# A first chunk of products behind block-by-block modulation, and the order of the loads before it

**Trace summary.** One profiled execution on the slowest core, in us unless ns is written; L12 is line 12 of the kernel. 1 busy time (PEld: TensorE's weight loads), 2 busy tenths in 40 slices (PEclk: granted clock), 3 DMA queues, 4 the chain that ended last, 5 costly groups with the idle time before them and its releaser, 6 DMA issues.

```text
span 1035.4 us, 18493 instructions
## 1 busy us (share of the span) xinstructions
PE 986.8 (95%) x6099; PEld 785.6 (76%) x6100; DVE 692.5 (67%) x1130; ACT 442.1 (43%) x869; POOL 212.0 (20%) x240
## 2 busy tenths in 40 slices
PE   6899999989999999999979999987999999999996
PEld 3799998989999897799956677665666666656665
DVE  3544888157598943459976554778677776766778
ACT  3444222254322235679961222213545454544534
POOL 3030000000000000214670000002343434334414
PEclk9999999999999999999999999999999999989999
DMA  9953433313334222142363323186679797979566
GB/s 363 343 214 123 145 137 143 123 62 122 122 129 150 110 83 93 42 133 63 81 207 140 110 115 122 71 323 236 218 219 332 225 324 237 340 219 329 135 166 281
DMA packets 58299, 184.54 MB, mean 178 GB/s; under 512 B 7781, under 2 KB 20711, under 8 KB 52103
## 3 DMA queue, kind: packets, MB, share of 16 engines
q1 hardware_dynamic: 48920, 151.02, 40.3%
q0 software_dynamic: 7632, 27.79, 11.2%
q10 hardware_dynamic: 1696, 5.10, 1.3%
HBM read 149.73 MB, written 34.16 MB: 178 GB/s over the span
## 4 chain that ended last, share of the span: by engine, by line
PE 78%; DVE 7%; DMA 6%; ACT 4%; issue 3%; POOL 2%; ACTq 0%; POOLq 0%; SPq 0%; DVEq 0%
PE psum L1442 37%; PE psum L1375 26%; PE psum L1419 5%; DMA RW<-h_scratch,idxc 3%; PE psum L1715 2%; PE psum L1299 1%; DMA RB<-in_w_exp 1%; DMA acc_scratch<-RE,idxsc 1%; PE psum L1315 1%; PE psum L1390 1%; PE psum L1607 1%; DMA gvec<-in_gvec 1%; ACT RA L1178 1%; PE psum L1557 1%; PE psum L1304 1%
## 5 line engine op out<-in xcount | busy, mean ns | idle before, releaser
L1375 PE MATMUL psum<-input_parts,weight_parts 128*128 128x320 f32 x1824 | 279.8, 311 | 2.9 <-DVE input_parts L1856 2.9
L1375 PEld LDWEIGHTS psum<-input_parts,weight_parts 128*128 128x128 f32 x1824 | 267.7, 188 | 11.6 <-issue 6.5
L979 ACT ACTIVATE weight_parts<-RW 128x1024 fp32r<-128x1024 f32 x46 | 48.7, 1058 | 213.3 <-PE psum L1375 167.9
L1442 PE MATMUL psum<-RB,RW 128*128 x270 | 124.6, 609 | 4.3 <-ACT heads_weight L1226 2.9
L1442 PE MATMUL psum<-expert_parts,row_of_slot 128*128 128x512 f32 x377 | 123.6, 395 | 2.2 <-DVE slot_parts L2403 1.1
L1863 DVE TENSOR_TENSOR weight_parts<-RW,weight_parts 128x1024 fp32r<-128x1024 f32 x46 | 56.3, 1225 | 103.1 <-ACT weight_parts L979 103.0
L1442 PEld LDWEIGHTS psum<-RB,RW 128*128 128x128 f32 x270 | 50.6, 196 | 59.5 <-issue 59.5
L1442 PEld LDWEIGHTS psum<-expert_parts,row_of_slot 128*128 128x128 f32 x377 | 70.7, 188 | 24.8 <-issue 10.4
L787 POOL TENSOR_TENSOR RE<-RE,RA 2x2304 f32<-2x2304 f32 (+1 forms) x2 | 9.0, 4523 | 337.3 <-DMA RA<-in_b_ada 337.2
L1442 PE MATMUL psum<-expert_parts,heads_weight 128*128 128x512 f32 x162 | 65.5, 458 | 0.0
L2422 DVE TENSOR_TENSOR expert_parts<-RB,expert_parts 128x1024 fp32r<-128x1024 f32 x54 | 63.7, 1221 | 1.4 <-ACT expert_parts L1247 0.9
(11 more groups left out here) (396 smaller groups left out, 1750.9 us busy)
## 6 DMA issues: line engine op xcount, KB each, us to landing
RB<-in_w_exp SPq DMA_DIRECT2D x48, 1024.0 KB, 9.0
RW<-in_w_in SPq DMA_DIRECT2D x46, 512.0 KB, 4.1
RW<-in_w_ada SPq DMA_DIRECT2D x34, 512.0 KB, 3.4
RA<-in_w_ada SPq DMA_DIRECT2D x10, 512.0 KB, 14.3
RW<-gm_scratch SPq DMA_DIRECT2D x20, 256.0 KB, 3.4
h_scratch<-RE SPq DMA_DIRECT2D x10, 512.0 KB, 2.7
acc_scratch<-RA SPq DMA_DIRECT2D x10, 512.0 KB, 3.6
RB<-acc_scratch SPq DMA_DIRECT2D x10, 512.0 KB, 8.2
```

Source lines behind the costliest of these rows:

```text
L979: nc.scalar.activation(spl[:, r, 0], raw[:, r], ACT.Copy).then_inc(whi_ok, 1)
L1375: last = nc.tensor.matmul(psum[:, 2 * r + g, 0:GW], spl[:, r, wv, k], hT[:, xv, k, g * GW:(g + 1) * GW], start=(k == 0 and wv == 0 and xv ...
L1442: return nc.tensor.matmul(out, lhsT, rhs, start=start, stop=stop, **kw_)
```

**Old kernel.**

| | us |
|---|---|
| median of 3 runs | 1035.8 |
| lowest and highest | 1033.95, 1035.85 |
| the profiled execution: its time | 1037.43 |
| the profiled execution: span of the core | 1035.4 |
| TensorE busy in the span | 986.8 (95%) |
| VectorE, ScalarE, GpSimd busy | 692.5, 442.1, 212.0 |

**Task.**

```python
mod = (jax.nn.silu(cvec) @ w_ada + b_ada)[..., None, :]
sh1, sc1, ga1, sh2, sc2, ga2 = jnp.split(mod, N_MOD, axis=-1)
h = rmsnorm(x, g1) * (1.0 + sc1) + sh1
p = h @ w_in
```

**Change tried.**

- The 16 column blocks become eight pairs, pair k being shift and scale of block k. Their new homes in SBUF are `RW`, `RC` and, for ten of them, the part of `RB` where the second half's inputs come to lie. Before, ten were in `RA`, under the transposed inputs.
- SP loads the five input tiles first (context tiles first), then pair 0, w_in 0, pairs 1 to 7. Before it loads the second half's tiles, it waits for all 16 products of `first_ada`.
- TensorE does, for each k: the 16 matmuls of pair k, the transposes of block k, the columns of pair k, and the six products of block k - 1. The second half keeps its order.
- ScalarE squares tile 0, does the silu, squares the rest; in `evac_half` each block has its own row copy, and the high part of w_in 0 stands behind the first of these copies.
- VectorE norms in plain order; each block has two operations of `modulation` ahead of its split; the low part of w_in 0 stands between `modulation(0)` and the first split.
- Counts waited for elsewhere follow (`ada_ev` + 4, `mod_ok` 16 in place of 6), and GpSimd's roots take the tiles in plain order. These lines are left out below.

```diff
-    INPUT_ORDER = (2, 3, 4, 0, 1, 5, 6, 7, 8, 9)
-    ADA_ORDER = (0, 1, 2, 3, 8, 9, 10, 11, 4, 5, 6, 7, 12, 13, 14, 15)
-    ADA_HOME = ((RW, 2), (RW, 3), (RA, 0), (RA, 1), (RA, 2), (RA, 5), (RA, 6), (RA, 7),
-                (RA, 3), (RA, 4), (RA, 8), (RA, 9), (RC, 0), (RC, 1), (RC, 2), (RC, 3))
-
-    ADA_LANDED = (0, 0, 1, 1, 2, 2, 3, 4, 5, 5, 6, 6, 7, 7, 8, 9)
+    ADA_HOME = [(RW, 2 * D), (RW, 3 * D)] + [(RC, i * D) for i in range(4)] + [(RB, NSLOT * HT + i * D) for i in range(ADA_FIRST - 6)]
...
     def ada_raw(q):
-        reg, i = ADA_HOME[q]
-        return reg[:, i * D:(i + 1) * D].rearrange("p (k n) -> p k n", k=KD)
+        reg, at = ADA_HOME[q]
+        return reg[:, at:at + D].rearrange("p (k n) -> p k n", k=KD)
...
-        for q in range(ADA_FIRST):
-            if q == ADA_FIRST // 2:
+        for t in range(HTILES):
+            src = a["x_prompt"][t * P:(t + 1) * P] if t < PT_TILES else a["x_sample"][(t - PT_TILES) * P:(t - PT_TILES + 1) * P]
+            sp.dma_start(xtile(t), src).then_inc(x_in[t], 16)
+        for k in range(KD):
+            for kind in range(2):
+                sp.dma_start(ada_raw(2 * k + kind), a["w_ada"][KD * kind + k]).then_inc(ada_in[k], 16)
+            if k == 0:
                 sp.dma_start(raw[:, 0], a["w_in"][0]).then_inc(raw_full[0], 16)
-            if q < HTILES:
-                t = (PT_TILES + q) % HTILES
-                src = a["x_prompt"][t * P:(t + 1) * P] if t < PT_TILES else a["x_sample"][(t - PT_TILES) * P:(t - PT_TILES + 1) * P]
-                sp.dma_start(xtile(t), src).then_inc(x_in[t], 16)
-            sp.dma_start(ada_raw(q), a["w_ada"][ADA_ORDER[q]]).then_inc(ada_in[ADA_LANDED[q]], 16)
...
                 load_proj(2, 0, 2, 1)
+                sp.wait_ge(ada_used, ADA_FIRST)
                 for t in range(HTILES, NT):
                     sp.dma_start(xtile(t), a["x_sample"][(t - PT_TILES) * P:(t - PT_TILES + 1) * P, :]).then_inc(x_in[t], 16)
...
-        for q, t in enumerate(INPUT_ORDER):
-
-            gp.wait_ge(ss_ok, q + 1)
+        for t in range(NT):
+
+            gp.wait_ge(ss_ok, t + 1)
...
-        act.wait_ge(cols_ok, 1)
-        nc.scalar.activation(silc[:, :, :], colv[:, C_CTX:C_G1].rearrange("p (s k) -> p k s", s=2), ACT.Silu)\
-            .then_inc(silc_ok, 1)
...
-        def first_rows(i):
-            act.wait_ge(ada_used, 4 * (i + 1))
-            c = ADA_ORDER[4 * i] * P
-            nc.scalar.activation(row1[:, c:c + 512], psum[:, 2 + i % 2, :], ACT.Copy).then_inc(ada_ev, 1)
-
-        for t in range(PT_TILES, HTILES):
+        def first_rows(k):
+            act.wait_ge(ada_used, 2 * (k + 1))
+            rows = row1[:, 2 * k * P:2 * (k + 1) * P]
+            nc.scalar.activation(rows, psum[:, 2 + k % 2, 0:2 * P], ACT.Copy).then_inc(ada_ev, 1)
+
+        squares_of_input(0)
+        act.wait_ge(cols_ok, 1)
+        nc.scalar.activation(silc[:, :, :], colv[:, C_CTX:C_G1].rearrange("p (s k) -> p k s", s=2), ACT.Silu)\
+            .then_inc(silc_ok, 1)
+        for t in range(1, HTILES):
             squares_of_input(t)
-        first_rows(0)
-        for t in range(PT_TILES):
-            squares_of_input(t)
-        first_rows(1)
...
             for k in range(KD):
                 g = h * KD + k
-                if h == 0 and k == 0:
-                    act.wait_ge(mod_ok, 3)
-                if h == 0 and k in (2, 3):
+                if h == 0:
                     first_rows(k)
-                if h == 0 and k == KD // 2:
-                    act.wait_ge(mod_ok, 6)
+                    if k == 0:
+                        high(0, 16, None)
+                    act.wait_ge(mod_ok, 2 * (k + 1))
                 act.wait_ge(tr_ps, g + 1)
                 if g >= 2:
                     act.wait_ge(hT_ok, 2 * (g - 1))
...
-        high(0, 16, None)
         for h in range(2):
             n0 = h * NCH
             evac_half(h)
...
-        def first_ada(i, filler=0):
-            if i >= 2:
-                pe.wait_ge(ada_ev, i - 1)
-            for j in range(4):
-                q = 4 * i + j
-                pe.wait_ge(ada_in[ADA_LANDED[q]], 16 * ADA_LANDED.count(ADA_LANDED[q]))
-                for k in range(KD):
-                    g = 32 * (k % 4)
-                    last = nc.tensor.matmul(psum[g:g + 2, 2 + i % 2, j * P:(j + 1) * P], silc[:, k, :], ada_raw(q)[:, k],
-                                            start=(k < 4), stop=(k >= 4))
+        def first_ada(k, filler=0):
+            if k >= 2:
+                pe.wait_ge(ada_ev, k - 1)
+            pe.wait_ge(ada_in[k], 32)
+            for kind in range(2):
+                for c in range(KD):
+                    g = 32 * (c % 4)
+                    last = nc.tensor.matmul(psum[g:g + 2, 2 + k % 2, kind * P:(kind + 1) * P], silc[:, c, :], ada_raw(2 * k + kind)[:, c],
+                                            start=(c < 4), stop=(c >= 4))
                 last.then_inc(ada_used, 1)
                 warm(filler)
...
-        def mod_columns(i, bank):
-            pe.wait_ge(ada_ev, i + 1)
-            for m in ADA_ORDER[4 * i:4 * i + 4]:
-                last = nc.tensor.matmul(psum[:, bank, 2 * m:2 * m + 2], row1[:, m * P:(m + 1) * P], gsel, start=True, stop=True)
+        def mod_columns(k):
+            pe.wait_ge(ada_ev, k + 1)
+            for q in (2 * k, 2 * k + 1):
+                last = nc.tensor.matmul(psum[:, 2 + k % 2, 2 * P + 2 * q:2 * P + 2 * q + 2], row1[:, q * P:(q + 1) * P], gsel,
+                                        start=True, stop=True)
             last.then_inc(cols_ps, 1)
...
         positions(0, HTILES - PT_TILES)
         pe.wait_ge(silc_ok, 1)
         pe.wait_ge(wcol_ok, 2)
-        first_ada(0)
-        mod_columns(0, 0)
-        first_ada(1, WARM)
-        mod_columns(1, 0)

...
-            def chunk(r, split, ev, first=False):
-
+            def block(r, k):
+                for wv, xv in ((0, 0), (0, 1), (1, 0)):
+                    for g in range(2):
+                        last = nc.tensor.matmul(psum[:, 2 * r + g, 0:GW], spl[:, r, wv, k],
+                                                hT[:, xv, k, g * GW:(g + 1) * GW],
+                                                start=(k == 0 and wv == 0 and xv == 0),
+                                                stop=(k == KD - 1 and wv == 1))
+                return last
+
+            def chunk(r, split, ev):
                 pe.wait_ge(wlo_ok, split)
                 if ev is not None:
                     pe.wait_ge(cm_ev, ev)
                 for k in range(KD):
-                    if first:
-                        if h == 0 and k in (1, 2):
-                            first_ada(1 + k)
-                        if h == 0 and k == 3:
-                            mod_columns(2, 2)
-                            mod_columns(3, 2)
-                        if k + 2 < KD:
-                            input_transposes(k + 2)
-                        pe.wait_ge(hT_ok, 2 * (KD * h + k + 1))
-                    for wv, xv in ((0, 0), (0, 1), (1, 0)):
-                        for g in range(2):
-                            last = nc.tensor.matmul(psum[:, 2 * r + g, 0:GW], spl[:, r, wv, k],
-                                                    hT[:, xv, k, g * GW:(g + 1) * GW],
-                                                    start=(k == 0 and wv == 0 and xv == 0),
-                                                    stop=(k == KD - 1 and wv == 1))
+                    last = block(r, k)
                 last.then_inc(cm_ps, 1)

-            input_transposes(0)
-            input_transposes(1)
-            chunk(n0 % 2, n0 + 1, evacuated(n0 - 1) if h else None, True)
+            def first_block(k):
+                pe.wait_ge(hT_ok, 2 * (KD * h + k + 1))
+                last = block(n0 % 2, k)
+                if k == KD - 1:
+                    last.then_inc(cm_ps, 1)
+
+            if h == 0:
+                for k in range(KD):
+                    first_ada(k, WARM if k < 2 else 0)
+                    input_transposes(k)
+                    mod_columns(k)
+                    if k == 1:
+                        pe.wait_ge(wlo_ok, 1)
+                    if k >= 1:
+                        first_block(k - 1)
+                first_block(KD - 1)
+            else:
+                input_transposes(0)
+                input_transposes(1)
+                pe.wait_ge(wlo_ok, n0 + 1)
+                pe.wait_ge(cm_ev, evacuated(n0 - 1))
+                for k in range(KD):
+                    if k + 2 < KD:
+                        input_transposes(k + 2)
+                    first_block(k)
...
         def norm(t):
-            dve.wait_ge(rstd_ok, 2 * (INPUT_ORDER.index(t) + 1))
+            dve.wait_ge(rstd_ok, 2 * (t + 1))
             nc.vector.tensor_scalar(xntile(t), xtile(t), ss[:, 2, t:t + 1], None, ALU.mult).then_inc(xn_ok, 1)

         for t in range(PT_TILES, HTILES):
             add_pos(t)
-        for t in INPUT_ORDER[0:HTILES]:
```

(32 more changed lines are left out.)

18 lines of the change are left out of this document (9 added, 9 removed).

**Predicted.** It took TensorE's chain to bound the kernel, with w_in 3's landing gating chunk 3. First chunk 0 plus late w_in 3 2.8 gave +2.8 us on the 1035.8 median: 1038.6 us, range 1035.5 to 1042.5.

**After the run.** The edit hardly moved the run time (+0.49%).

The changed kernel takes 1043.47 us (median of 11 runs, 1038.19 to 1046.07); the kernel before, run beside it, 1037.13 (11 runs, 1033.95 to 1043.32). The ratio is 1.0049, with an interval of 1.0028 to 1.0071: slower by 5.1 us, by 2.9 to 7.4. The profiled execution of the changed kernel took 1040.43 us, its span is 1038.5.

What follows compares the result with a forecast made beforehand.

Steps and rivals of the forecast that it cites:

- a stall with the clock unchanged: Ahead of chunk 3: late w_in 3 idles TensorE 2.1 to 5 us, no clock fall; the forecast branch, chance 0.47.
- Transposes 0 at 19.5: Prologue: the first block's transposes start at 19.5 us instead of 24.8, behind the last root and one norm.
- 3.0 us a block: Prologue loop: pair, transposes, columns and six products, tied to evacuation and split, take 6.0 us for two blocks.
- The first chunk ends 0.4 us earlier: End of prologue: last six products run 44.9 to 45.9, so chunk 1 starts at 46.0; 1 us of doubt each way.
- First tile at 40.8: Second half's loads: SyncE issues the first input tile at 40.8 us, behind the 16th modulation product, instead of 27.
- Landing restarts 3.4 later, 19.9 - 0.6 us of service, w_in 3 at 62.2: DMA queue: landings restart at 42.9 instead of 39.5, same bytes follow; w_in 3 lands 2.8 us later than 59.4.
- Cover of 0.1 us, part ready 1.95 behind the landing: Ahead of chunk 3: scalar's part is ready at 64.15, with 0.1 us to spare before; chunk 3 starts at 65.0.
- The sum, 0 + 2.8: Whole kernel: 0 for the first chunk, its 0.4 hidden, plus 2.8 us for late w_in 3.
- the clock falls: Rival: idle TensorE drops to half clock at chunk 3, taken as 1.7 us, 1040.3; chance 0.19 together with a late loop.
- Full rate: Rival: loads move at full rate, w_in 3 lands between 58.2 and 61.5, time 1035.4 to 1037.8; chance 0.28.
- Faster by the loop: Rival: prologue blocks take 2.5 us, first chunk ends 3 us earlier, time 1033; chance 0.06.
- The change doesn't do what it says: Rival: pairs land late and DMA sets the prologue loop; ruled out at 2.66 a pair against 3.0 a block; no chance given.

Runs made afterwards that it cites:

- e1_home: Changed kernel with other homes for the pairs, so the second half's loads wait for nothing but the queue; 1039.78 us against 1036.99 for before, ratio 1.0020.
- e2_late_loads: Kernel before with one added wait: the second half's loads stand behind the first half's last transposes; 1045.02 us against 1036.99, ratio 1.0071.
- e9_w3_first: Changed kernel with w_in 3 loaded between the second half's five tiles and their ten position rows; 1040.67 us against 1035.69 for before, ratio 1.0043.
- e3_fill: Changed kernel with 16 short matmuls in each of two prologue waits of TensorE; 1041.2 us against 1036.99 for before, ratio 1.0035.
- again_after: Changed kernel once more, unchanged, one execution for a second profile; 1044.49 us, span 1042.1.
- e7_ahead: Changed kernel with the next pair and its transposes ahead of the previous block's products on TensorE; one execution, 1045.16 us.
- e4_no_rows: Changed kernel without the second half's ten position-row loads and the wait for them; only first 65 us read, 16.0 us from first tile's issue to w_in 3's split.
- e6_home_fill_ahead: Changed kernel with other homes for the pairs, short matmuls in two waits, and next pair and transposes ahead of previous block's products; 1033.62 us against 1037.56, ratio 0.9955.
- e5_home_fill: Changed kernel with other homes for the pairs and short matmuls in two prologue waits; 1034.0 us against 1037.56 for before, ratio 0.9974.
- again_before: Kernel before once more, unchanged, one execution for a second profile (the repeat); 1036.5 us, span 1034.7.
- e8_wait16: Kernel before with the changed kernel's wait for the 16th modulation product ahead of the second half's loads; one execution, 1031.87 us.

**Why the prediction came out as it did.**

The forecast was slower, at +2.8 us, with 0.66 for slower; measured is +5.1 (2.9 to 7.4). In absolute terms the changed kernel's 1043.47 is above the range of 1035.5 to 1042.5; that range was reckoned from 1035.8 for the kernel before, which ran at 1037.13 beside it, and 5.1 us on top of 1035.8 would be inside. The direction and the mechanism were right: the gain of the early transposes is eaten by the loop, the load of the second half's tiles hangs on the 16th modulation product, the queue runs dry, w_in 3 is late, and TensorE's slot waits for it. e1_home (no wait: no stall), e2_late_loads (the delay alone: 8.0) and e9_w3_first (the delay without w_in 3 behind it: no stall) show each link. The sizes were too small. That 5.1 is inside owes something to luck: the traces of the first half lose 8.0 and 6.9, and the branch that was given the most weight, a stall with the clock unchanged (0.47), is not the one that came.

**Transposes 0 at 19.5**: 19.43. **3.0 us a block**: 3.13. "The first chunk ends 0.4 us earlier" was wrong, it ends 1.35 later: e3_fill, without half clock, starts the last block at 45.70, so 0.9 of the 1.35 goes with the clock and 0.4 is the loop's. Against the 44.9 predicted, 45.70 is 0.8 late, six steps that each took 0.13 more than I had.

**First tile at 40.8**: 42.57. Pair 2 started at 25.80 instead of 24.7 (half clock from 20.5 to 24), and five steps cost 0.13 more each: 1.1 + 0.65. "DMA idle from about 38 to 42": 18, 8 and 45 GB/s in the three windows from 38 to 44.

**Landing restarts 3.4 later, 19.9 - 0.6 us of service, w_in 3 at 62.2**: 65.94. This is the first term that was mis-sized. From the first tile's issue to w_in 3 I had 21.4 us; it took 23.4. The first tile landed 3.7 after issue instead of 3.4; the rest is the step "I count 0.6 us less of slow rate". There is more of it, not less: the stores now end before the last position rows, and those run at 216 to 268 GB/s from 58 to 64, next to nothing else. The bound for all loads at the slow rate gave 65.1, and even that was passed because the start was 1.8 late as well. With 1.8 for the start, 0.3 for the latency and 1.6 for the rate, 62.2 becomes 65.9. The rate's part varies: from the first tile's issue to w_in 3 it is 23.4 here, but 22.1 in again_after, 22.2 in e3_fill and 24.1 in e7_ahead.

**Cover of 0.1 us, part ready 1.95 behind the landing**: the 1.95 is right: 65.94 + 1.95 = 67.89, slot at 67.99. The cover is right for an execution that begins like the first profile. "Each microsecond by which w_in 3 lands later is a microsecond of TensorE" is not true of every execution: in the repeat the cover is 3.9, and e2_late_loads loses 6.5 for 10.4. One profile could not show this. Chunk 3 was predicted at 65.0 and started at 69.11 (the half clock is in the slot too).

**The sum, 0 + 2.8**: 6.5 + 1.5. The 1.5 are the rival "the clock falls", which I had at 0.19 with the late loop and priced at 1.7; it happened behind the stall, and also behind the two waits of 2.0 us, one of which I had named ("a similar fall could come between some 17 and 19.5") and not put into the sum. The clock is the second term that was mis-sized: it stood at nothing in the sum and took 1.5 behind the stall. For that rival the Trainium skill ("TensorE: Matmul & The Clock Gate", section "What's actually happening") says that idleness puts the array at half clock and activity brings it back; the windows agree, 0.50 behind the wait at 44.6 and 1.00 with fillers in it. Not every wait of that length does it, as the last section shows.

**The other rivals.** *Full rate*: w_in 3 did not land by 61.5; e4_no_rows speaks against its condition, that the rows are not what is slow. *Faster by the loop*: it "decides from about 2.6 us a block". 2.89 was reached by e7_ahead and gave 0.3, because the queue was still late. Once the queue was early and the waits were filled (e6_home_fill_ahead), 2.91 was enough for a gain. *The change doesn't do what it says*: it does, pairs are there in time.

**What stays open.** The lag of a single trace and the timed medians do not agree term by term. After, e3_fill, e1_home and e5_home_fill have lags of 8.0, 6.0, 2.9 and 0.95 and differences of 5.1, 3.6, 2.1 and -2.7 us. Most of these would fit if a typical execution of before begins like the repeat, 3 us later than its first profile; the repeat shows that this start exists, but not how often. e9_w3_first, with 2.7 and 4.5, doesn't fit even then.

The start may also be what the fillers change. Of the ten profiled executions without fillers four began slowly (again_before, e2_late_loads, again_after, e4_no_rows), of the three with fillers (e3_fill, e5_home_fill, e6_home_fill_ahead) none. If fillers make the quick start certain, part of the gain of e5_home_fill and e6_home_fill_ahead has nothing to do with the new order, and the kernel before would have it too. Three executions are too few to say so, and that kernel was not run.

**What to carry to other kernels.**

A wait put into a queue cost nothing while the transfers ahead of it kept DMA busy until it was over (e8_wait16, one execution); once the queue runs dry, everything behind the wait is late by the dry time plus a fresh latency, and what pays is the one transfer whose cover is used up, here one weight block behind ten slow broadcasts. Look for that transfer before moving loads, and ask whether the new home of a buffer is what forces the wait: another home took it away (e1_home). Finer interleaving makes short waits of TensorE, and those can cost twice, by the wait and by the clock behind it; a few idle products in them took the lag from 8.0 to 6.0, and from 2.9 to 0.95, in the traces. And profile both kernels more than once before calling a cover used up: here it was 0.1 us in one execution and 3.9 in the next.

**What the runs showed of the hardware.**

**Two microseconds of idleness were enough for half clock in some places and not in others.** TensorE waited 2.04 us before 19.43 and 2.02 before 46.62 in after; the granted clock was 0.62 and 0.52 from 20 to 24 and 0.50 from 48 to 50. With the second wait cut to 0.17 by products (e3_fill) it stayed at 1.00; with 1.74 (e7_ahead) it stayed at 1.00 too. Later in the kernel a longer wait did nothing. In after:

```profile
537.20 7.13 PE L1444 MATMUL psum<-RS,RB 128*128 128x512 f32 x16 [2.38 <-DVE RE L2135]
```

```profile
538.00:540.00 2.00, 2.00 (x6) 0.88 (x5) 0.64 (x1) 0.20 (x1) 1.84 (x3) 1.00 1.00 401
```

The same products of e7_ahead, behind a wait of 2.57 us, fell to half clock (0.50 from 540 to 542). So the length of a wait alone does not tell. After 3.60 us of idleness half clock cost 1.5 us; after 2.47 (again_after) it lasted 3.5 us, after 5.12 (e7_ahead) and 6.51 (e2_late_loads) 6.9.

**The first switch to full rate comes at different times in the same kernel.** Before's products ran at full rate (0.62 for 16) from about 17 us in one execution and from about 26 in the repeat (1.03 for 16), although TensorE had been at work in much the same way; this alone is 3.1 us at the mark. In again_after and e4_no_rows it came only at about 30. The windows show a clock of 1.00 in the slow stretch too. There the durations of equal instructions tell the clock, not the column; this row is the repeat's:

```profile
20.00:22.00 2.00, 2.00 (x24) 0.89 (x28) 1.03 (x2) 0.34 (x2) 1.40 (x3) 1.00 1.03 410
```

**Broadcast loads run at little over half the rate.** With the ten position rows (one row of the table to 64 partitions each) under way, DMA showed a full share at 216 to 282 GB/s; without them, full tiles ran at 416 to 420. Whether it is the broadcast, the 64 partitions or the small size (131 KB, 2 KB to a partition) that makes them slow was not tested.
